# A hybrid attention block on eight cores: zeros until the first data, roots on GpSimd, and the keys' transposes inside the first gate projection

**Profile.** The page is one execution under the profiler, slowest core; times in us unless marked ns, Lnnn a source line. Parts: engine busy times, 40 slices in busy tenths (PEclk is TensorE's granted clock), DMA queues, the critical chain, the costliest instruction groups (busy, mean ns, idle before and its releaser), DMA issues. The chain is left out here.

```text
span 484.6 us, 6823 instructions; the slowest of 8 cores (480.3 to 484.6 us)
## 1 busy us (share of the span) xinstructions
PE 460.0 (95%) x2548; PEld 381.9 (79%) x2548; DVE 330.0 (68%) x588; ACT 261.9 (54%) x486; POOL 19.7 (4%) x39
## 2 busy tenths in 40 slices
PE   1799989989999999999999999999999999999995
PEld 1778868878887888888888888888888987788884
DVE  2599768877677777998888863452652458796743
ACT  3684769977555445645655533541654435445451
POOL 5800000000000000000000000000000000000020
PEclk9989999999999999999999999999999999999998
DMA  6976965396911441232112145322154244229502
GB/s 189 330 281 202 336 253 183 80 327 245 326 54 43 137 147 67 72 103 85 67 66 82 50 143 216 134 93 66 41 183 168 88 173 174 87 88 347 212 7 88
DMA packets 17169, 73.10 MB, mean 151 GB/s; under 512 B 2160, under 2 KB 2416, under 8 KB 12016
## 3 DMA queue, kind: packets, MB, share of 16 engines
q1 hardware_dynamic: 17136, 72.66, 43.9%
HBM read 71.60 MB, written 1.05 MB: 150 GB/s over the span
## 5 line engine op out<-in xcount | busy, mean ns | idle before, releaser
L1197 DVE SCALAR_TENSOR_TENSOR w_lo<-w_raw,col_s,w_hi 128x512 fp32r<-128x512 f32 (+1 forms) x128 | 85.6, 733 | 34.2 <-ACT w_hi L955 34.1
L640 PE MATMUL bank<-w_hi,own_hi 128*128 128x512 f32 (+1 forms) x240 | 94.1, 392 | 5.0 <-DVE w_lo L1197 3.1
L640 PE MATMUL bank<-w_lo,own_hi 128*128 128x512 f32 (+1 forms) x240 | 92.3, 385 | 0.0
L955 ACT ACTIVATE w_hi<-w_raw,col_s 128x512 fp32r<-128x512 f32 (+1 forms) x128 | 79.8, 704 | 23.0 <-DMA w_raw<-in_w 22.9
L640 PE MATMUL bank<-w_hi,own_lo 128*128 128x512 f32 (+1 forms) x240 | 90.2, 385 | 0.0
L640 PEld LDWEIGHTS bank<-w_hi,own_hi 128*128 128x128 f32 x240 | 45.5, 190 | 15.0 <-DVE w_lo L1197 5.1
L640 PEld LDWEIGHTS bank<-w_lo,own_hi 128*128 128x128 f32 x240 | 45.4, 189 | 9.0
L640 PEld LDWEIGHTS bank<-w_hi,own_lo 128*128 128x128 f32 x240 | 45.4, 190 | 8.3
L640 PE MATMUL bank<-w_hi,pre_t_hi 128*128 128x512 f32 x112 | 44.6, 398 | 0.0
L640 PE MATMUL bank<-w_lo,pre_t_hi 128*128 128x512 f32 x112 | 43.8, 391 | 0.0
L640 PE MATMUL bank<-kd_hi,row_hi 128*128 128x512 f32 x112 | 43.7, 390 | 0.0
(11 more groups left out here) (208 smaller groups left out, 815.7 us busy)
## 6 DMA issues: line engine op xcount, KB each, us to landing
w_raw<-in_w SPq DMA_DIRECT2D x40, 1024.0 KB, 6.1
pre_stat<-in_xn SPq DMA_DIRECT2D x14, 512.0 KB, 8.2
pre_t_raw<-in_xt SPq DMA_DIRECT2D x14, 512.0 KB, 3.3
row_raw<-in_xn SPq DMA_DIRECT2D x28, 256.0 KB, 2.6
x_stat<-in_xn SPq DMA_DIRECT2D x3, 512.0 KB, 20.7
w_raw<-in_w SPq DMA_DIRECT2D x2, 512.0 KB, 8.2
own_raw<-in_xt SPq DMA_DIRECT2D x2, 512.0 KB, 10.7
x_end<-in_xn SPq DMA_DIRECT2D x2, 512.0 KB, 8.1
```

What stands on the lines that cost most here:

```text
L640: return nc.tensor.matmul(dst, weights, moving, start=start, stop=stop)
L955: ins = A(piece(w_hi, n, k), piece(w_raw, n, k), ACT.Copy, scale=g)
L1197: ins = STT(piece(w_lo, n, k), piece(w_raw, n, k), g, as_f32(piece(w_hi, n, k)), ALU.mult, ALU.subtract)
```

**Starting point.**

| what | value |
|---|---|
| time, median of 3 runs | 500.37 us (488.54 to 501.35) |
| the profiled execution: its time, its span | 486.42 us, 484.6 us (cores 480.3 to 484.6) |
| TensorE busy (page, part 1) | 460.0 us, 95% |
| VectorE, ScalarE, GpSimd busy | 330.0, 261.9, 19.7 us |
| TensorE waits for weights' low parts (waits) | 13.7 us in 2 waits, the longest 10.7 us |
| from TensorE's last matmul to the end (chain of waits) | 479.14 to 484.6 us |

**Computes.**

```python
h = rmsnorm(x, g_pre)
q_a, k_a, v_a, lr_a, z_a, q_b, k_b, v_b, z_b, m_a, m_b = split(h @ w_in)   # 1024 -> 7440 columns
log_a = log_sigmoid(lr_a @ w_decay_up + b_decay_up) / 16
# per chunk of 64 tokens:  S = S * exp(sum log_a) + k_decayed^T v ;  o_a = q_a S
o_a = rmsnorm(o_a, g_gla) * silu(z_a);            y_a = o_a @ w_branch_gla
o_b = window_attention(rope(q_b), rope(k_b), v_b, sinks) * silu(z_b); y_b = o_b @ w_branch_swa
y = sigmoid(m_a + b_a) * y_a + sigmoid(m_b + b_b) * y_b
x = x + rmsnorm(y @ w_out, g_post)
```

**Change tried.** The halo tile of 128 tokens becomes 64 tokens, whose high and low parts lie side by side in one 128-column operand, so that two products replace three; VectorE adds the two row halves afterwards. TensorE multiplies zeros from the start of the program until the first weights, and between the first pieces. The first five halves are announced piece by piece, and the own tokens in three parts. Two more low parts are made ahead of the rotations of the keys. The roots and the scaled sines and cosines go to GpSimd (a power and two Newton steps), the roots of the earlier tokens in three groups, and the squares of the last eight earlier tiles go into the steps of branch A. The keys' transposes run inside the first gate projection. The updates of two chunks alternate in TensorE's row halves. Banks of the jobs from GO 1 on are exchanged, VectorE takes GO 0 after UP 3, and the last output tile is computed in two column halves.

```diff
-INSIDE = {("zB", 0): [("QT", 0), ("QT", 1)], ("zB", 1): [("PT", 0)],
+INSIDE = {("zB", 0): [("KT",), ("QT", 0), ("QT", 1)], ("zB", 1): [("PT", 0)],
...
+VECTOR_ORDER = [job for job in PLAN if job[0] != ("GO", 0)]
+VECTOR_ORDER.insert([job for job, _ in VECTOR_ORDER].index(("UP", 3)) + 1, (("GO", 0), (M0, M1)))
...
+NWARM = 25
+NPIECED = 5
...
-        (("qB", 1), (("kv",), None), (("kv",), None)),
-        (("zB", 0), (None, None), (("qB", 0), None)),
-        (("zB", 1), (("KT",), None), (("KT",), None)),
+        (("qB", 1), (("kv",), None), (("kv",), IN_KV)),
+        (("zB", 0), (None, None), (IN_KV, ("qB", 0))),
+        (("zB", 1), (("KT",), IN_ZB), (("KT",), ("PT", 0))),
...
-            go(halo[0][:, :, :], xt[0], own_in[0])
+            go(halo_raw[:, :, :], xh, halo_in)
...
-                    pe.wait_ge(w_lo_ok, n)
+                    if n >= NPIECED:
+                        pe.wait_ge(w_lo_ok, n - NPIECED + 1)
...
+                        if n < NPIECED and t == 0:
+                            pe.wait_ge(first_lo_ok, pieces_before(n) + k + 1)
...
+            def keep_warm(n, width):
+                for _ in range(n):
+                    ins = mm(bank[D0][:, 0:width], junk[:, 0:P], junk[:, 0:width])
+                return ins
...
             def key_values(job):
-                for t, (b, c0_) in enumerate(((P0, 0), (P0, 2 * P), (P1, 0))):
-                    pe.wait_ge(own_lo_ok[t], 1)
+                pe.wait_ge(warm_ok, 1)
+                keep_warm(NWARM, W)
+                pe.wait_ge(halo_lo_ok, 1)
+                dst = take(job, P0)
+                for kt in range(KT):
+                    if kt:
+                        keep_warm(5 if kt == KH else 1, W // 2)
+                    pe.wait_ge(first_lo_ok, kt + 1)
+                    mm(dst[:, 0:2 * P], halo[:, kt, :], piece(w_hi, 0, kt), kt == 0, False)
+                    mm(dst[:, 0:2 * P], halo[:, kt, :], piece(w_lo, 0, kt), False, kt == KT - 1)
+                keep_warm(3, W // 2).then_inc(warm_read, 1)
...
             def updates(job):
-                for o, b in enumerate(BANKS[job]):
-                    dst = take(job, b)
+                for o in range(2):
+                    both = [(BANKS["UP", 2 * t + c][o], take(("UP", 2 * t + c), BANKS["UP", 2 * t + c][o]))
+                            for c in range(2)]
                     for h in (2 * o, 2 * o + 1):
+                        for c, (b, dst) in enumerate(both):
+                            toks = slice(c * CH, (c + 1) * CH)
...
                 if kind == "kv":
-                    ins = rstd(ssum[:, 0:NT + 1], 1.0 / D, rs[:, 0:NT + 1])
...
+                    for n in [n for n in LO_BEFORE if LO_BEFORE[n] == IN_KV]:
+                        split_half(n)
+                    dve.wait_ge(trig_ok, 1)
...
-                    link(rstd(osum[:, t, :], 1.0 / DV, ors[:, t, :]))
-                    link(TS(orh[:, t, :], ors[:, t, :], half_rs[:, 1 + t:2 + t], None, ALU.mult))
+                    dve.wait_ge(orh_ok, t + 1)
...
+            def root(total, scale, dst):
...
+                link(TS(mean, total, scale, EPS, ALU.mult, ALU.add))
+                link(TT(dst, mean, power, ALU.pow))
+                for k in range(2):
+                    link(TT(t, dst, dst, ALU.mult))
+                    link(TT(t, t, mean, ALU.mult))
+                    link(TS(t, t, -0.5, 1.5, ALU.mult, ALU.add))
+                    ins = TT(dst, dst, t, ALU.mult)
...
+            for t in range(NT):
+                pool.wait_ge(osq_ok, t + 1)
+                link(root(osum[:, t, :], 1.0 / DV, ors[:, t, :]))
+                TS(orh[:, t, :], ors[:, t, :], half_rs[:, 1 + t:2 + t], None, ALU.mult).then_inc(orh_ok, 1)
```

More of the change, by code:

```diff
@@ L292, in build @@
         pre_t = [token_tile(f"pre_t{n}", pre_t_at + 8 * K1 * n, pre_t_at + 8 * K1 * n + 4 * K1) for n in range(2)]
-        halo = token_tile("halo", pre_t_at, pre_t_at + 4 * K1)
+        halo_raw = tile("halo_raw", [P, KT, CH], f32, pre_t_at)
+        halo = tile("halo", [P, KT, P], f32r, pre_t_at + 4 * K1)
         row_at = mem.take(16 * K1)
@@ L297, in build @@
         row_hi = [tile(f"row_hi{n}", [P, W], f32r, row_at + 4 * K1 * n + 2 * K1) for n in range(NROW)]
-        pre_stat = [tile(f"pre_stat{n}", [P, D], f32, pre_t_at + 4 * K1 * n) for n in range(2)]
         kd_at = mem.take(4 * K1 * NPRE)
+        pre_stat = [tile(f"pre_stat{n}", [P, D], f32, at) for n, at in enumerate(
+            (pre_t_at, pre_t_at + 4 * K1, kd_at + 4 * K1 * (NPRE - 2), kd_at + 4 * K1 * (NPRE - 1)))]
         kd_f = [tile(f"kd_f{n}", [P, QK], f32, kd_at + 4 * K1 * n) for n in range(NPRE)]
@@ L392, in build @@
         half_rs = tile("half_rs", [P, NST], f32)
-        nw = [tile(f"nw{n}", [P, NPRE], f32) for n in range(3)]
+        nw = [tile(f"nw{n}", [P, NPRE], f32) for n in range(4)]
         nsink = tile("nsink", [P, HEADS_B], f32)
@@ L400, in build @@
         first_mean, rms, ers = (tile(n, [P, NT], f32) for n in ("first_mean", "rms", "ers"))
+        third_sum = tile("third_sum", [P, 1], f32)
         assert mem.top <= nc.sbuf_base + nc.sbuf_bytes_remaining, mem.top
@@ L421, in build @@
         w_in = [sem(f"w_in{n}") for n in range(NRING)]
-        own_in = [sem(f"own_in{n}") for n in range(NT + 1)]
+        halo_in, own_in = sem("halo_in"), [sem(f"own_in{t}") for t in range(NT)]
         stat_in = [sem(f"stat_in{n}") for n in range(NT + 1)]
@@ L425, in build @@
         row_in = [sem(f"row_in{n}") for n in range(NROW)]
-        pre_stat_in = [sem(f"pre_stat_in{n}") for n in range(2)]
+        pre_stat_in = [sem(f"pre_stat_in{n}") for n in range(4)]
         first_in = [sem(f"first_in{n}") for n in range(2)]
@@ L430, in build @@
         w_hi_ok, w_lo_ok, w_used = sem("w_hi_ok"), sem("w_lo_ok"), sem("w_used")
-        own_hi_ok = sem("own_hi_ok")
-        own_lo_ok = [sem(f"own_lo_ok{t}") for t in range(NT + 1)]
+        halo_hi_ok, halo_lo_ok, own_hi_ok, own_lo_ok = (
+            sem(n) for n in ("halo_hi_ok", "halo_lo_ok", "own_hi_ok", "own_lo_ok"))
+        halo_sum_ok, no_sum_ok = sem("halo_sum_ok"), sem("no_sum_ok")
         pre_hi_ok, pre_lo_ok = sem("pre_hi_ok"), sem("pre_lo_ok")
@@ L461, in half_cols, with pieces_before, stat_slot, stat_loads @@
             return slice(j * W, (j + 1) * W)
+        OWN_PARTS = [(0, slice(0, KH)), (0, slice(KH, KT)), (1, slice(0, KT))]
+        def pieces_before(n):
+            return 0 if n == 0 else KT + (n - 1) * KH
+        def stat_slot(n):
+            return n % 2 if n < NFIRST else 2 + n % 2
+        def stat_loads(n):
+            return (n if n < NFIRST else n - NFIRST) // 2 + 1
+        def rates_before(s):
+            return 1 if s < NT else 2 + sum(1 for first, _ in ROOTS[1:] if s - NT >= first)
         def wait_full(eng, job, b):
@@ L585, in _ @@
             for t in range(NT):
-                go(own[t][0][:, :, :], xt[1 + t], own_in[1 + t])
+                go(own[t][0][:, :, :], xt[1 + t], own_in[t])
             load_half(1)
@@ L589, in _ @@
             load_half(3)
-            for t in range(NT + 1):
+            go(x_stat[0][CH:P, :], xn[0, CH:P, :], stat_in[0])
+            for t in range(1, NT + 1):
                 go(x_stat[t][:, :], xn[t], stat_in[t])
@@ L613, in _ @@
                     go(bias_b[:, :], rows[:, QK + D:QK + 2 * D], bias_b_in)
-                if job in STAT_JOBS[:NPRE // 2]:
+                if job in (("K", 0), ("K", 1)):
+                    load_stat(NFIRST + job[1])
+                if job[0] == "K" and job[1] >= NT + 1 and NFIRST + job[1] - 1 < NPRE:
+                    load_stat(NFIRST + job[1] - 1)
+                if job in STAT_LOADS:
                     for o in range(2):
-                        load_stat(2 * STAT_JOBS.index(job) + o)
+                        load_stat(2 * STAT_LOADS.index(job) + o)
                 if job == ("zA", 0):
@@ L657, in project_chunk @@
                 if job == PLAN[-1][0]:
-                    order = [(half, t) for t in range(NT) for half in range(2)]
+                    order = [(half, t) for t in range(NT - 1) for half in range(2)]
                 for step, (half, t) in enumerate(order):
@@ L679, in project_chunk, with last_tile @@
                         ins.then_inc(w_used, 1)
+                if job == PLAN[-1][0]:
+                    last_tile(job, toks[NT - 1])
+            def last_tile(job, toks):
+                for c in range(2):
+                    b = BANKS[job][NT - 1 + c]
+                    dst = take(job, b)
+                    cols_ = slice(c * W // 2, (c + 1) * W // 2)
+                    for kt in range(KT):
+                        r = SLOT[chunk_halves(job)[kt // KH]]
+                        ins = three(dst[:, 0:W // 2], [part[:, kt, :] for part in toks],
+                                    (w_hi[r][:, kt % KH, cols_], w_lo[r][:, kt % KH, cols_]), kt == 0, kt == KT - 1)
+                    ins.then_inc(full[b], 1)
             def start_of_state(job, state_banks, half, r):
@@ L697, in start_of_state @@
```

(133 more changed lines are left out.)

146 lines of the change are left out of this document (66 added, 80 removed), and 2 rows, old and new, of tables (LO_BEFORE, START).

**After the run.** The edit saved 0.57% of the run time.

| | before | after |
|---|---|---|
| time, median of 5 runs | 500.37 us (488.31 to 501.35) | 485.58 us (484.51 to 501.79) |
| ratio of the times, 95% interval | | 0.9943 (0.9922 to 0.9963) |
| the profiled execution: its time, its span | 486.42, 484.6 us | 484.51, 482.7 us |
| spans of the eight cores | 480.3 to 484.6 us | 480.8 to 482.7 us |

In some executions of most of these kernels two or more cores are granted a lower clock and the time is about 498 us or more; the ratios leave these out, the medians do not. So the change is worth 0.6%, about 2.8 us, where 7.1 us were forecast.

What follows compares the result with a forecast made beforehand. TensorE, busy for 95% of the span, was taken to bound the kernel. The terms 4.8 + 1.6 - 1.5 + 2.2 = 7.1 us off 486.4 us gave about 479 us, range 473 to 491 us.

Steps and rivals of the forecast that it cites:

- I take off 1.5 us: 24 to 28 us and after: VectorE, nearly full, must end its rotations before the queries' transposes; 1.5 us of gain given back.
- VectorE's busy shares: Around the first query projection, VectorE was read as nearly full before the change: 3.93 and 3.69 of 4 us.
- 4.8 us were forecast for the start: First query projection: pieces and a smaller halo let it start near 19.9 us instead of 24.72, a gain of 4.8 us.
- should end in time: Before the first query projection: key and value products, with eight matmuls fewer, should end in time for its earlier start.
- The slow clock of the first projection, put at 1.6 us: 24 to 28 us: clock granted at 0.57, a loss of about 1.6 us that an uninterrupted start on zeros should avoid.
- the 2.2 forecast: Later state updates of two chunks: alternating between row halves saves 1.1 us in each of two blocks, 2.2 us.
- the risk of GpSimd's serial roots at 10 us: Rotations and branch A's transposes: serial roots stall TensorE some 10 us, time about 490 us; slower by over 2% 0.05.

**Why the prediction was wrong.**

**The step that failed is the term "I take off 1.5 us".** The forecast let the first query projection start earlier, took off 1.5 us because VectorE's rotations must end before the queries' transposes, counted on GpSimd's roots to relieve VectorE, and kept the rest. The lead was not reduced there but used up. In the changed kernel TensorE waits 1.4 us for the rotated keys to leave their banks and 4.0 us for the rotated queries, and behind that wait the clock is granted at 0.62, which costs about 1.7 us more: 7.1 us in all. The first scores start at 63.56 us, later than before (61.73 us). This is the main cause of the small gain, and a run shows it: with half the work of the query rotations left out, the last rotated query came at 52.5 instead of 57.2 us, TensorE did not wait for it, the clock at the transposes stayed at 1.00, and the kernel took 480.25 us, 1.0% less than the changed kernel. All of the 4.5 us won at the scores were still there 48 us later.

**The trace of before held the number.** VectorE ended its last query rotation at 54.57 us there (an addition from 53.88 us, 0.69 us long), and TensorE began the transposes that need it at 56.74 us:

```profile
53.88 0.69 DVE L1358 TENSOR_TENSOR q_rope<-q_rope,turn 128x512 f32<-128x512 f32 x1
56.74 1.91 PE L717 MATMUL bank<-mat_raw,q_rope 128*128 128x128 f32 x16
```

So TensorE could come 2.2 us earlier on this core (1.0 us as the median of the eight) and no more unless VectorE did too. VectorE came later instead. In the changed kernel the same addition starts at 56.52 us, 2.6 us later (2.5 us as the median), and on every core TensorE begins the transposes within 0.1 us of its end:

```profile
56.52 0.69 DVE L1436 TENSOR_TENSOR q_rope<-q_rope,turn 128x512 f32<-128x512 f32 x1
```

I read VectorE's busy shares instead, 3.93 and 3.69 of 4 us, and guessed.

**Why VectorE came later and not earlier.** Its work up to the last rotated query hangs on data that arrive no sooner: the own tokens' sums (31 to 32 us; VectorE took them up at 30.7 us before) and the weights' high parts (the next one starts at 33.64 us, 32.96 before). Taking 4.0 us of roots and scalings off VectorE left it idle for 6.8 us between 29.3 and 41.7 us, and adding the halo's row halves gave it 0.9 us of new work. With the roots back on VectorE the last rotated query came at 56.0 us on the core that was read, with the two added low parts put behind the keys' rotations at 58.9 us, and with the own tokens' squares taken over one column of 1,024 at 56.7 us (medians of the cores 56.5, 58.3 and 56.2, for 56.4 in the changed kernel); the times were 0.9966, 0.9975 and 0.9936 of the kernel before, for 0.9943. No single one of these is the limit. Loading the tokens for the sums ahead of the later weight halves was not tried, so what would bring VectorE forward stays open.

**The start and the clock.** 4.8 us were forecast for the start and 3.7 us came: the projection started at 21.01 instead of 19.9 us, because the key and value products ended only then, having waited 0.79 us for the own tokens' low part. I had written that they "should end in time". The slow clock of the first projection, put at 1.6 us, did go, but the zeros were not needed for that: in the run without them the projection also started without a wait on all eight cores, and the clock was 1.00 from 21.9 to 30 us on all of them. What the zeros brought was a start 1.1 us earlier (medians of the cores, 19.9 and 21.0 us), and nothing at the end: without them the kernel took 0.9944 of the kernel before. After the wait of 4.0 us for the rotated queries the clock was 0.62. The Trainium skill, in "TensorE: Matmul & The Clock Gate", section "What's actually happening", says that the lower clock is the default and that activity releases it. The trace agrees with these numbers.

**What was right.** The state updates of two chunks, alternating between row halves, fell from 2.96 to 2.00 us for 16 matmuls, twice, 1.9 us for the 2.2 forecast.

**What was not in the sum.** Moving eight tiles' squares off ScalarE in branch B saved time that I did not count: the stretch from the first scores to branch B's output projection fell from 52.1 to 48.2 us, and with the squares put back it was 51.6 us. The same squares lengthened branch A's steps, which was not counted either: the stretch behind it went from 256.7 to 258.1 us, and back to 256.5 us with the squares put back. The two together saved 2.5 us on the slowest cores, nearly all of the 2.8 us that were left, and that was luck: with the squares put back the kernel took 487.79 us in one execution, and the kernel before beside it 486.9 to 489.8 us. Branch A's output transposes wait 1.39 us instead of 0.37, since GpSimd needs 4.0 us for the root of four columns, from 418.59 us, where VectorE needed 2.6 us; the forecast had put the risk of GpSimd's serial roots at 10 us, and it cost 1.0 us. The last tile in two column halves took 0.3 us longer on TensorE and brought 0.3 us behind it.

By these terms the lead on the slowest core goes from 3.7 us at the first projection through -1.8 us at the scores to 1.6 us at the last matmul and 1.9 us at the end of the span.

**What to carry to other kernels.**

When TensorE gets ahead, the gain ends at the next product of another engine that it needs: read when that product was ready in the old trace, and when TensorE took it. The difference (2.2 us here) is all that can be passed on, unless that engine's own inputs come earlier too, and less if the change makes that engine later (2.6 us here). Taking work off an engine that waits for data only turns the work into idle time, and a wait of TensorE can cost its length again in part through the clock (1.7 us behind 4.0 us here).

**What the runs showed of the hardware.**

GpSimd's speed depended on what VectorE did. The same kind of scaling of 128x32 took 0.28 to 0.36 us while VectorE stood idle (37.15 to 38.69 us) and 0.65 to 0.80 us while it made a low part from two operands. This is GpSimd's timeline in the changed kernel:

```profile
38.18 0.36 POOL L1719 TENSOR_SCALAR cos_r<-cos_t,rs 128x32 f32<-128x32 f32 x1
38.51 0.35 POOL L1720 TENSOR_SCALAR sin_r<-sin_t,rs 128x32 f32<-128x32 f32 x1
38.84 0.76 POOL L1721 TENSOR_SCALAR sin_r<-sin_t,rs 128x32 f32<-128x32 f32 x1
39.58 0.80 POOL L1719 TENSOR_SCALAR cos_r<-cos_t,rs 128x32 f32<-128x32 f32 x1
```

From the first instruction of the root to the last scaling it took 9.6 us there, and 6.5 us in the kernel with the low parts behind the rotations, where VectorE was idle throughout. The Trainium skill, in "SBUF — State Buffer", section "SBUF: two separate sides", says that GpSimd and VectorE hold one pair of ports exclusively, also when a VectorE operation has two inputs in SBUF. The trace agrees with these two numbers.

A power on three or four columns took 0.88 to 1.04 us on GpSimd, beside 0.2 us for a product of the same size.

A wait did not always cost the clock. In one execution of the changed kernel core 1 waited 2.03 us for the rotated keys and its clock stayed at 1.00 in the 3 us behind it, while core 5 waited 2.14 us and was granted 0.54. The waits of 2.4 to 4.0 us for the rotated queries were followed by 0.52 to 0.85 on all eight cores.
